# Expert routing by scattering token rows into per-expert slots in DRAM, instead of lists of token numbers

## The chip, the cores and the metric

The kernel runs on one core of one Trainium2 chip. The metric is the device time of one launch in microseconds (us). Three runs of the kernel before took 1784.22, 1785.23 and 1790.99 us, so the median is 1785.23 us.

## The reference, cut to what matters

One inference step of a two-layer hybrid model for 384 tokens (128 context tokens, 256 latent tokens) of 1024 numbers each, all in fp32. The first layer has a recurrent mixer and a dense SwiGLU. The second has attention and then a layer of 8 experts, inner width 2816, of which each token uses the two with the highest router score (`TOP_K` is 2):

```python
def moe(x, w_router_l, wg, wu, wd):
    logits = (x @ w_router_l).astype(jnp.float32)
    top_v, top_i = lax.top_k(logits, TOP_K)
    gates = jax.nn.softmax(top_v, axis=-1)
    combine = jnp.sum(jax.nn.one_hot(top_i, N_EXPERTS, dtype=jnp.float32) * gates[..., None], axis=-2)
...
    out = jnp.zeros_like(x)
    for e in range(N_EXPERTS):
        out = out + combine[..., e:e + 1] * swiglu(x, wg[e], wu[e], wd[e])
    return out
```

## The kernel before

Everything is one program with hand-placed semaphores: each engine has its own list of instructions, and a wait on a semaphore is the only order between engines. Tokens lie in three tiles of 128. `hn` is the normalised input of the expert layer (`hn_t` holds it turned, features on partitions).

**The rounds.** The expert layer runs as a loop of rounds (`one_round`). One round takes 128 rows of `hn` that belong to one expert, and that expert's whole weights, which SyncE's queue (SP) brings as 36 units of up to 1 MB each (`unit_fill`, L637), twelve units ahead. For precision each weight unit is split into a high part (`unit_high`, ScalarE, L1080, tile `e_hi`) and the rest (`unit_low`, VectorE, L1467, tile `e_lo`), and TensorE multiplies three times (L1985 for gate and up, L1998 for down). There are 8 rounds, one per expert, and further rounds for experts that have more than 128 tokens. In this data there are nine. The round's 128 rows come into the tile `xg`, TensorE turns them (`turn_gathered`, L1639), ScalarE and VectorE make `e_x` from them (`turned_in`, L1108 and L1573), and the first product of the round waits for that.

**The routing, before the first round.** TensorE multiplies by the router (L1939) and turns `hn` back to token rows (24 turns, six PSUM banks). VectorE copies three of the six banks to `xn` (L1474), ScalarE the others (L1089), and ScalarE's queue stores the rows in the DRAM tensor `hn_rows` (L1092). VectorE finds the two highest scores of each token and builds a mask of token against expert (L1479 to L1489). TensorE multiplies the mask by triangular ones, which gives each token's rank within its expert and each expert's count (L1951, L1954). From the rank VectorE builds, for each expert and tile, a 128 by 384 matrix that has a one where the token has that rank (`slot_hot`, L1502), and TensorE multiplies it by the token numbers (L1963): the result is a list of token numbers by slot. Between these, VectorE makes the list of rounds (`over`, L1515 to L1540) and data for the last round (`last_row`, `last_at`, L1542 to L1546), and then the index table `idx_all` (L1550 to L1556). Then it signals `route_ok`. GpSimd (POOL), which waits for `route_ok`, copies the first column of the table and issues an indirect load of 128 rows of `hn_rows` into `xg` (L727, L730).

**The buffers.** `slot_hot` lies where units 2 to 5 of `e_hi` come to lie. So only units 0 and 1 of the first round are split before the routing, and units 2 to 5 after `route_ok`.

**The end of a round.** POOL stores the round's result in the DRAM tensor `y_rows` (L754), 384 slots per expert, which it has filled with zeros during the dense layer (L715, started when the second weight step there is through). In the last round's time POOL loads each token's two results from `y_rows` by index (L763) and adds them up. The last round's own result stays on chip and is added by a product with a one-hot matrix that POOL builds from `last_at` (L742, L745).

## Time and profile before

| | |
|---|---|
| median of 3 runs | 1785.23 us |
| profiled execution, first to last instruction (its span) | 1790.6 us |
| TensorE (PE) busy | 1668.6 us, 93% |
| VectorE (DVE) busy | 1105.1 us, 62% |
| ScalarE (ACT) busy | 906.0 us, 51% |
| GpSimd (POOL) busy | 157.6 us, 9% |
| moved by DMA | 466.01 MB |
| chain that ended last | PE 82%, DVE 8%, issue 5%, ACT 4%, DMA 1% |

The profiler reports no other time for the profiled execution than its span. How to read the profile: a busy share is an average over stages with different limits. The change lies in one stage, between the last work on `hn` and the first product of the first round (about 850 to 902 us after the start), so that stage is read on its own below. In a timeline row the columns are the start in us, the duration in us, the engine (SPq, POOLq and so on are an engine's queue), the line, the operation, the tile written and the tiles read, the shape, the number of instructions merged into the row, and in brackets the idle time before it and what ended that. "issue" is time in which the engine waited for nothing that the profile shows.

### The profile page before, as it was taken

What the parts mean: (1) busy time and instruction counts of PE and PEld (TensorE: products, weight loads), DVE (VectorE), ACT (ScalarE), POOL (GpSimd) and SP (SyncE); (2) the same over time, 40 slices, a digit from 0 to 9 for tenths busy, and PEclk for the clock granted to TensorE, in tenths of its full rate; (3) what the DMA queues carried; (4) which work ended last, traced back from release to release, by engine and by line L of the source; (5) the groups of instructions that cost most, each with busy time, mean ns of one, the idle gap of its engine ahead of it and who ended that gap; (6) DMA issues with size and microseconds to landing.
All of it is one profiled execution on the core that took longest, in us unless ns stands there. A gap on an engine that the chain in (4) does not pass through costs nothing.

```text
span 1790.6 us, 21381 instructions
## 1 busy us (share of the span) xinstructions
PE 1668.6 (93%) x7972; PEld 1307.6 (73%) x7972; DVE 1105.1 (62%) x1035; ACT 906.0 (51%) x954; POOL 157.6 (9%) x101
## 2 busy tenths in 40 slices
PE   4999988999996899998689999999999999999996
PEld 2455546888886899774678888888888888888774
DVE  1324135333324622542677989889798979797996
ACT  3251124223324222312266868777777768686863
POOL 2000000100000200000030000000000000000383
PEclk8999999999998899999589999999999999999998
DMA  9978942853233533303378999999999999999991
GB/s 351 326 254 323 334 161 83 288 196 128 64 137 83 131 104 111 114 1 113 131 276 300 392 353 394 374 366 387 355 394 347 395 347 396 346 397 346 395 366 47
DMA packets 240527, 466.01 MB, mean 260 GB/s; under 512 B 29148, under 2 KB 72376, under 8 KB 240472
## 3 DMA queue, kind: packets, MB, share of 16 engines
q1 hardware_dynamic: 227808, 435.19, 67.7%
q0 software_dynamic: 6304, 22.12, 3.4%
q10 hardware_dynamic: 6360, 7.94, 1.3%
q8 instruction: 38, 0.62, 0.1%
q14 instruction: 17, 0.14, 0.0%
HBM read 447.35 MB, written 17.86 MB: 260 GB/s over the span
## 4 chain that ended last, share of the span: by engine, by line
PE 82%; DVE 8%; issue 5%; ACT 4%; DMA 1%; SPq 0%; DVEq 0%; ACTq 0%
PE ps L1985 26%; PE ps L1998 10%; PE ps L1764 10%; PE ps L1731 6%; PE ps L1781 5%; PE ps L1639 5%; DVE e_lo L1467 3%; PE ps L1820 3%; PE ps L1747 2%; PE ps L1921 2%; PE ps L1664 2%; ACT e_hi L1080 2%; PE ps L1858 2%; PE ps L1889 1%; PE ps L1840 1%
## 5 line engine op out<-in xcount | busy, mean ns | idle before, releaser
L1467 DVE TENSOR_TENSOR e_lo<-e_raw,e_hi 128x2048 fp32r<-128x2048 f32 (+1 forms) x324 | 695.2, 2170 | 107.3 <-ACT e_hi L1080 104.3
L1080 ACT ACTIVATE e_hi<-e_raw 128x2048 fp32r<-128x2048 f32 (+1 forms) x324 | 569.2, 1771 | 129.3 <-PE ps L1985 90.1
L1985 PE MATMUL ps<-e_hi,e_x 128*128 128x512 f32 (+1 forms) x1728 | 511.3, 376 | 7.1 <-DVE e_x L1573 7.1
L1985 PEld LDWEIGHTS ps<-e_hi,e_x 128*128 128x128 f32 x1728 | 316.4, 189 | 66.9 <-issue 10.8
L1985 PE MATMUL ps<-e_lo,e_x 128*128 128x512 f32 (+1 forms) x864 | 321.4, 372 | 0.0
L1998 PE MATMUL ps<-e_hi,e_h 128*128 128x512 f32 x792 | 223.5, 393 | 0.0
L1985 PEld LDWEIGHTS ps<-e_lo,e_x 128*128 128x128 f32 x864 | 163.3, 189 | 27.2
L1764 PE MATMUL ps<-split,hi_x 128*128 128x512 f32 (+1 forms) x576 | 172.1, 383 | 4.8 <-DVE lo_x L1344 4.8
L1998 PEld LDWEIGHTS ps<-e_hi,e_h 128*128 128x128 f32 x792 | 148.8, 190 | 30.2
L1998 PE MATMUL ps<-e_lo,e_h 128*128 128x512 f32 x396 | 122.9, 392 | 0.0
L1764 PEld LDWEIGHTS ps<-split,hi_x 128*128 128x128 f32 x576 | 103.9, 191 | 24.5 <-issue 5.2
L1731 PE MATMUL ps<-hn_t,ring 128*128 128x386 f32 x320 | 110.8, 499 | 1.4 <-DVE hn_t L1211 1.4
L1764 PE MATMUL ps<-split,lo_x 128*128 128x512 f32 (+1 forms) x288 | 108.9, 378 | 0.0
L1731 PEld LDWEIGHTS ps<-hn_t,ring 128*128 128x128 f32 x320 | 59.9, 192 | 55.5 <-issue 17.1
L1998 PEld LDWEIGHTS ps<-e_lo,e_h 128*128 128x128 f32 x396 | 74.9, 189 | 15.8
L1781 PE MATMUL ps<-extra_split,h_split 128*128 128x512 f32 x264 | 78.5, 397 | 0.7 <-DVE h_split L1370 0.7
L1333 DVE TENSOR_TENSOR split<-ring,split 128x1024 fp32r<-128x1024 f32 (+1 forms) x48 | 52.1, 1130 | 41.8 <-ACT split L957 41.8
L986 ACT ACTIVATE work<-ps 128x256 f32<-128x256 f32 (+1 forms) x36 | 13.2, 367 | 112.8 <-PE ps L1764 112.8
L1128 ACT ACTIVATE e_h<-ps 128x512 fp32r<-128x512 f32 (+1 forms) x54 | 30.5, 565 | 77.5 <-PE ps L1639 77.5
L1359 DVE TENSOR_TENSOR work<-work,ps 128x256 f32<-128x256 f32 (+1 forms) x36 | 14.3, 397 | 84.5 <-ACT work L986 84.5
L754 POOL DMA_DIRECT2D y_rows<-y_out x8 | 4.6, 578 | 676.8 <-ACT y_out L1139 676.8
L1764 PEld LDWEIGHTS ps<-split,lo_x 128*128 128x128 f32 x288 | 54.7, 190 | 10.6
(279 smaller groups left out, 1919.8 us busy)
## 6 DMA issues: line engine op xcount, KB each, us to landing
e_raw<-in_moe_w_gate_dram SPq DMA_DIRECT2D x90, 1024.0 KB, 11.0
e_raw<-in_moe_w_up_dram SPq DMA_DIRECT2D x90, 1024.0 KB, 11.4
e_raw<-in_moe_w_down_dram SPq DMA_DIRECT2D x90, 1024.0 KB, 11.0
ring<-in_w_mod_dram SPq DMA_DIRECT2D x36, 1024.0 KB, 7.0
mod_extra<-in_w_mod_dram SPq DMA_DIRECT2D x12, 1024.0 KB, 7.5
ring<-in_w_qkv_dram SPq DMA_DIRECT2D x6, 2048.0 KB, 8.9
ring<-in_w_in_dram SPq DMA_DIRECT2D x5, 2048.0 KB, 12.4
ring<-in_ffn_w_gate_dram SPq DMA_DIRECT2D x10, 1024.0 KB, 7.8
```

The costliest lines, as they stand in the source:

```text
L1080: act.activation(high_part(c), raw(c), ACT.Copy).then_inc(hi_ok, 1)
L1333: dve.tensor_tensor(low, raw, high.bitcast(F32), ALU.subtract).then_inc(lo_ok, 1)
L1467: dve.tensor_tensor(low_part(c), raw(c), high_part(c).bitcast(F32), ALU.subtract).then_inc(lo_ok, 1)
L1639: return pe.transpose(dst, src, ident[0:src.shape[0], 0:src.shape[0]])
L1664: ins = pe.matmul(ps[32 * k:32 * k + 32, 6 + b % 2, :], cond[:, n % 2 * 4 + k, :], mod_unit(n)[:, k, :], start=(n % 2 == 0), stop=(n % 2 = ...
L1731: ins = pe.matmul(ps[:, n % PB, 0:W], slab(f)[:, k, m * P:(m + 1) * P], hn_t[:, k, :], start=(k == 0), stop=(k == KC - 1))
L1747: ins = pe.matmul(ps[:, OUT_BANKS[3 * f + t], :], y_t[:, k, TOK[t]:TOK[t] + P], slab(F_OUT + f)[:, k, :], start=(i == 0), stop=(i == KC - 1))
L1764: ins = pe.matmul(ps[:, 0, 0:2 * w], xt(c_), split[:, j % 2, part, c_, 0:2 * w], start=(c_ == 0 and n == 0), stop=(c_ == KC - 1 and n == 2))
L1781: ins = pe.matmul(ps[:, 2 + 2 * k + hf, :], h_split[:, part, f, :], wt[:, f, hf * 512:(hf + 1) * 512], start=(j == 0 and f == 0 and i == 0 ...
L1820: ins = pe.matmul(ps[:, n % 6, 0:W], qk_split(n, part)[:, k, :], tokens[:, k, :], start=(k == 0 and i == 0), stop=(k == KC - 1 and i == 2))
L1985: ins = pe.matmul(out, e_x[:, xt, ci, :], wt[:, kk, :], start=(ci == 0 and m == 0), stop=(ci == KC - 1 and m == 2))
L1998: ins = pe.matmul(ps[:, 2 + hf, :], e_h[:, part, f, :], wt[:, ff, hf * 512:(hf + 1) * 512], start=(j == 0 and f == 0 and m == 0), stop=(j ...
```

## The change

The DRAM tensors `hn_rows` and `y_rows` become one, `e_rows`: 8 times 384 slots and 128 rows more. A token's slot with an expert is 384 times the expert's number plus its rank there. POOL writes every token's row of `hn` to its two slots with six indirect stores (three tiles, two choices each) and a round loads its 128 adjacent rows with a plain DMA. The one-hot matrices, the products by token numbers, the index table and the copies of its columns are left out, and so are the three stores to `hn_rows`. All slots have to be zero beforehand, so POOL zeroes 12.5 MB rather than 9 MB (1 MB is 2^20 bytes here). Rows of the last round hold `hn` and no result, so the loads at the end take a second index list (`pos_back`) that sends those tokens to zero rows.

```diff
+            slots = [e_rows[e * TILES * P:(e + 1) * TILES * P, :] for e in range(EXPERTS)]
+            for dst in (*slots, e_rows[EXPERTS * TILES * P:, :]):
...
+            pool.wait_ge(rows_zero, 16 * (EXPERTS + 1))
+            pool.wait_ge(pos_ok, 1)
+            for t in range(TILES):
+                pool.wait_ge(hk_ok, 2 * (t + 1))
+                for k in range(2):
+                    pool.indirect_dma_start(
+                        out=e_rows, out_offset=bass.IndirectOffsetOnAxis(ap=pos_i[:, 3 * k + t:3 * k + t + 1], axis=0),
+                        in_=xn_tok[:, t, :], in_offset=None,
+                    ).then_inc(scattered, 16)
+            pool.wait_ge(scattered, 16 * 2 * TILES)
+            pool.dma_start(xg[:, :], e_rows[0:P, :]).then_inc(gathered, 16)
             pool.wait_ge(route_ok, 1)
-            pool.wait_ge(hk_st, 16 * TILES)
-            gather(slice(0, 1), 1)
...
             with pool.Fori(0, last) as i:
-                gather(bass.ds(i + 1, 1), i + 2)
+                pool.dma_start(xg[:, :], e_rows[bass.ds(row_next, P), :]).then_inc(gathered, 16)
...
-            for u in range(2):
+            for u in range(4):
                 unit_high(u, 0)
             for n in range(6):
-                if n % 2:
-                    act.dma_start(hn_rows[t * P:(t + 1) * P, :], xn_tok[:, t, :]).then_inc(hk_st, 16)
+                act.wait_ge(hk_ps, n + 1)
+                act.activation(xn_tok[:, t, hf * 512:(hf + 1) * 512], ps[:, n, :], ACT.Copy).then_inc(hk_ok, 1)
             act.dma_start(fin_b[:, :], final_g.partition_broadcast(P)).then_inc(s_fin, 16)
+            for u in range(4, BLOCK):
+                unit_high(u, 0)
...
-            for u in range(2):
+            for u in range(4):
                 unit_low(u, 0)
-            for n in range(0, 6, 2):
-                dve.tensor_copy(xn_tok[:, t, hf * 512:(hf + 1) * 512], ps[:, n, :]).then_inc(hk_dve, 1)
...
+            ordered(dve.tensor_reduce(pos_f, picked, AX_X, ALU.add))
+            dve.tensor_copy(pos_i[:, :], pos_f).then_inc(pos_ok, 1)
...
             dve.sem_inc(route_ok, 1)
-            for u in range(2, BLOCK):
+            for u in range(4, BLOCK):
                 unit_low(u, 0)
             turned_in(1)
+            ordered(dve.tensor_reduce(last_row, flag, AX_X, ALU.add))
...
+            dve.tensor_copy(pos_back[:, :], pos_y).then_inc(back_ok, 1)
...
-            for t in range(TILES):
-                for b in range(t + 1):
-                    pe.matmul(ps[:, 7, t * 8:(t + 1) * 8], before if b == t else ones, mask[:, b, :],
-                              start=(b == 0), stop=(b == t))
+            pe.matmul(ps[:, 7, 0:24], before, marks, start=True, stop=False)
+            pe.matmul(ps[:, 7, 8:24], ones, marks[:, 0:16], start=False, stop=False)
+            pe.matmul(ps[:, 7, 16:24], ones, marks[:, 0:8], start=False, stop=True)
-            for e in range(EXPERTS):
-                pe.wait_ge(hot_ok, TILES * (e + 1))
...
-                        ins = pe.matmul(ps[:, 7, o:o + 2], slot_hot[:, e % 2, t, ch * P:(ch + 1) * P],
-                                        token_ids[:, t, :],
...
+            pe.wait_ge(hk_ok, 2 * TILES)
             turn_gathered(16)
+            pe.wait_ge(route_ok, 1)
```

Where the instructions stand. VectorE, from the mask on, before (`route` holds all the small routing tables, `split` is here the one-hot matrix):

```order
L1489 TENSOR_TENSOR route<-route 128x24
L1491 COPY route<-ps 128x24
L1492 CAST token_ids<-k_sb 128x6
L1494 COPY route<-ps 128x8
L1495 SCALAR_TENSOR_TENSOR route<-route 128x24
L1496 TENSOR_SCALAR route<-route 128x24
L1502 TENSOR_SCALAR split<-k_sb,route 128x384 x9
L1507 TENSOR_TENSOR route<-route,k_sb 128x24
L1502 TENSOR_SCALAR split<-k_sb,route 128x384 x3
L1510 TENSOR_TENSOR route<-route 128x24
```

and VectorE at the same place after:

```order
L1469 TENSOR_TENSOR route<-route 128x24
L1471 COPY route<-ps 128x8
L1472 TENSOR_TENSOR route<-ps,k_sb 128x24
L1475 TENSOR_TENSOR route<-route 128x24 x2
L1476 TENSOR_REDUCE route<-route 128x6
L1477 CAST pos_i<-route 128x6
L1481 MEMSET over 1x50
L1483 TENSOR_SCALAR got<-route 128x8 x2
L1484 SCALAR_TENSOR_TENSOR got<-k_sb,got 128x16
```

The slots (`pos_i`) now stand six rows behind the mask, ahead of the list of rounds, and the one-hot matrices are gone.

POOL at the first load of rows, before:

```order
L719 TENSOR_TENSOR work<-work,k_sb 128x6144
L724 TENSOR_LOAD over
L724 ISA x2
L727 COPY idx_now<-idx_all 128x1
L730 DMA xg<-hn_rows,idx_now 128x1024
L742 TENSOR_SCALAR vec_rows<-k_sb,small,route 128x128
L742 TENSOR_SCALAR got<-k_sb,small,route 128x128
L745 TENSOR_TENSOR vec_rows<-vec_rows,got 128x128
```

and POOL there after:

```order
L710 TENSOR_TENSOR work<-work,k_sb 128x6144
L718 DMA e_rows<-xn,pos_i 3200x1024 x6
L723 DMA xg<-e_rows 128x1024
L726 TENSOR_LOAD over
L726 ISA x2
L731 TENSOR_SCALAR vec_rows<-k_sb,small,route 128x128
L731 TENSOR_SCALAR got<-k_sb,small,route 128x128
L734 TENSOR_TENSOR vec_rows<-vec_rows,got 128x128
```

The six indirect stores stand ahead of the first load, and the wait for `route_ok` (with the register load from `over`) behind it.

VectorE just ahead of the first round, before:

```order
L1556 CAST idx_all<-work 128x16
L1558 CAST pos_i<-route 128x6
L1560 TENSOR_SCALAR route<-route 128x3
L1561 RECIPROCAL route<-route 128x3
L1562 TENSOR_TENSOR route<-route 128x3
L1467 TENSOR_TENSOR e_lo<-e_raw,e_hi 128x2048 x4
L1566 TENSOR_LOAD over
L1566 ISA x2
L1573 TENSOR_TENSOR e_x<-ps,e_x 128x512 x2
```

and VectorE there after:

```order
L1501 TENSOR_SCALAR over<-got 1x1
L1504 SCALAR_TENSOR_TENSOR got<-k_sb,got 128x16
L1453 TENSOR_TENSOR e_lo<-e_raw,e_hi 128x2048 x2
L1515 TENSOR_TENSOR e_x<-ps,e_x 128x512 x2
L1522 TENSOR_REDUCE small<-got 128x1
L1523 TENSOR_SCALAR small<-got 128x1
L1524 TENSOR_TENSOR small<-small 128x1
```

Two of the four splits have moved ahead of the routing, and the last round's data, the gate weights and the register load have moved behind `e_x`.

## Rows read from the trace of the kernel before

**Rows 1.** Busy time by window: us, then PE, PEld, DVE, ACT, POOL, clock, DMA
```profile
996.00:1092.00 96.00, 94.46 (x453) 78.71 (x452) 83.15 (x51) 71.74 (x54) 3.84 (x3) 1.00 1.01 375
```

**Rows 2.** Timeline of the routing, from the first splits to the ranks
```profile
851.85 4.49 DVE L1467 TENSOR_TENSOR e_lo<-e_raw,e_hi 128x2048 fp32r<-128x2048 f32 x2 [2.19 <-ACT e_hi L1080]
859.76 5.07 PE L1639 MATMUL ps<-k_sb,hn_t 128*128 128x128 f32 x24
...
864.92 0.17 DVE L1479 COPY route<-ps 128x24 f32<-128x24 f32 x1
...
867.47 0.18 DVE L1489 TENSOR_TENSOR route<-route 128x24 f32<-128x24 f32 x1
867.71 2.65 PE L1951 MATMUL ps<-route,k_sb 128*128 128x8 f32 x12 [2.87 <-DVE route L1489]
...
870.21 1.43 PE L1954 MATMUL ps<-route,k_sb 128*128 128x8 f32 x6
```

**Rows 3.** One line's instructions (one-hot matrices): ns min/median/max, first and last start
```profile
L1502 DVE TENSOR_SCALAR split<-k_sb,route x24: 409/415/421, 872.5 to 884.6; 128x384 fp32r<-128x384 f32 x24
```

**Rows 4.** Timeline: list of rounds, index table, first load, first product
```profile
880.34 0.10 DVE L1515 MEMSET over<- 1x50 int32 x1
...
886.93 0.23 DVE L1540 SCALAR_TENSOR_TENSOR work<-k_sb,work 128x16 f32<-128x16 f32 x1
...
889.81 0.17 DVE L1556 CAST idx_all<-work 128x16 uint32<-128x16 f32 x1
...
890.94 0.18 POOL L727 COPY idx_now<-idx_all 128x1 uint32<-128x1 uint32 x1 [273.25 <-DVEq L1557]
892.01 1.05 POOL L730 DMA_INDIRECT xg<-hn_rows,idx_now  x1 [0.89 <-POOL idx_now L727]
892.02 9.02 DVE L1467 TENSOR_TENSOR e_lo<-e_raw,e_hi 128x2048 fp32r<-128x2048 f32 x4 [1.24 <-ACT e_hi L1080]
...
896.63 1.94 PE L1639 MATMUL ps<-k_sb,xg 128*128 128x128 f32 x8 [10.17 <-DMA xg<-hn_rows,idx_now]
898.61 1.08 ACT L1108 ACTIVATE e_x<-ps 128x512 fp32r<-128x512 f32 x2 [1.23 <-PE ps L1639]
...
900.96 1.27 DVE L1573 TENSOR_TENSOR e_x<-ps,e_x 128x512 fp32r<-128x512 f32 x2
...
902.37 0.79 PE L1985 MATMUL ps<-e_hi,e_x 128*128 128x512 f32 x1 [3.79 <-DVE e_x L1573]
```

**Rows 5.** POOL's timeline in the last round: indirect loads of results
```profile
1708.74 2.77 POOL L763 DMA_INDIRECT got<-y_rows,pos_i  x1 [0.27 <-POOL x L772]
1711.82 1.82 POOL L763 DMA_INDIRECT got<-y_rows,pos_i  x1 [0.30 <-issue]
```

**Rows 6.** Windows, columns as in Rows 1 (clock share, DMA share, GB/s last)
```profile
893.00:896.40 3.40, 0.00 (x0) 0.00 (x0) 3.40 (x2) 3.40 (x3) 3.35 (x2) 0.50 0.51 157
872.00:875.00 3.00, 1.31 (x7) 1.35 (x7) 2.46 (x10) 0.00 (x0) 0.00 (x0) 0.50 0.96 391
865.00:867.50 2.50, 0.00 (x0) 0.00 (x0) 2.12 (x17) 0.47 (x1) 0.00 (x0) 1.00 0.96 382
902.30:905.30 3.00, 2.94 (x7) 2.36 (x8) 0.00 (x0) 0.00 (x0) 2.67 (x4) 0.50 0.00 0
```

**Rows 7.** DMA issues by tensor: size each and median us to landing
```profile
y_rows<-y_out POOLq DMA_DIRECT2D x8, 512.0 KB, 6.6
...
hn_rows<-xn ACTq DMA_DIRECT2D x3, 512.0 KB, 3.2
```

**Rows 8.** Issue to landing of POOL's nine zeroing stores (L715), min/median/max
```profile
DMA to landing us min/median/max: 5.7/18.6/29.0
```

**Rows 9.** Dense layer: issue of an up block, its use, landing times (L596)
```profile
338.09 7.65 SPq L596 DMA_DIRECT2D ring<-in_ffn_w_up_dram  x1
...
DMA to landing us min/median/max: 10.1/10.2/27.8
...
379.61 3.89 ACT L957 ACTIVATE split<-ring 128x1024 fp32r<-128x1024 f32 x4
```

222 lines of the change are left out of this document (83 added, 139 removed).

## The prediction

> **What bounds the kernel now.** I first read the busy time by window. In a whole round TensorE is busy 94.46 of 96 us at a clock share of 1.00 [rows 1], so the nine rounds run at TensorE's pace, and each round's DMA is asked for by TensorE's progress. What a change saves ahead of the first round therefore moves all rounds forward by as much, and a change inside a round saves nothing unless it is on TensorE. Then I read the stretch ahead of the first round in order of time. TensorE ends its turns of `hn` at 859.76 + 5.07 = 864.83 and the ranks at 870.21 + 1.43 = 871.64 [rows 2]. From there to 889.98 VectorE builds 24 one-hot matrices [rows 3], the list of rounds and the index table [rows 4]. POOL issues the first load at 892.01, TensorE has the rows at 896.63 after 10.17 us of idling, and the first product of the first round starts at 902.37 [rows 4]. That start is the point that I forecast.
>
> **VectorE ahead of the ranks.** Two more splits (4.49 / 2 = 2.25 us each [rows 2]) come ahead of the scores and three copies go to ScalarE. VectorE is at 851.85 + 4 x 2.25 = 860.9 then, and starts on the scores 4.0 us earlier than 864.92 [rows 2]. The way from there to the mask took 867.65 - 864.92 = 2.7 us, and now has two operations fewer (0.2 each), so the mask is there at 863.2. TensorE gets to it at 864.83 only, since its turns stand ahead: that, and not VectorE, is now late. ScalarE has six copies rather than three and two more splits, and must have the splits done before its first bank. Its own first two feed VectorE's from 851.85 on, so it is ahead of VectorE all the way. Cover: the turns. Without them these moves would cost up to 3 us.
>
> **The ranks.** Six small products (12 records, 2.65 us) become three; the counts (1.43 us) stay [rows 2]. At the old pace that is 2.65 / 2 + 1.43 = 2.8 us, ending at 867.7. But in 865.0 to 867.5 the granted clock share was 1.00, against 0.50 later [rows 6], with TensorE idle there, after its turns. On that level of 2.4 GHz the products could take half, ending at 866.3. I take 867.2, between the ends. Seven small VectorE operations follow (0.18 us and a gap of 0.03 each [rows 2]; one overlaps): 1.2 us, so the slots are known at 868.4 (867.5 to 868.9). The rows of `hn` are copied by then: TensorE's turns end at 864.83 and ScalarE trails them.
>
> **Six scatters.** POOL takes between 0.27 us [rows 5] and 0.9 us (889.98 to 890.94, with a register load [rows 4]) to start after a wait. I take 0.4, so 868.8. The trace shows no indirect store, so I price it by the indirect loads of the same 512 KB. An issue takes 1.05 us when nothing is in its way [rows 4] and 1.82 to 2.77 us beside VectorE's splits, with 0.3 us between two [rows 5]. VectorE makes the list of rounds first (880.34 to 887.16, less six one-hot matrices of 0.415 us: 4.3 us [rows 3, 4]), till about 873, and then the last two splits, till about 877.5. So four scatters go free, 4 x 1.35 = 5.4 us, and two under splits, 2 x 2.6 = 5.2 us: the sixth is issued by 879.1. All free would be 875.6, all hindered at 2.77 us 887.9. The last lands 896.63 - 893.06 = 3.6 us behind its issue [rows 4]: 882.7. The engines' own bound: one load kept them busy for 0.51 x 3.40 = 1.73 us, and the gate and norm rows, which ScalarE asks for at the same time as before, for 0.96 x 3.0 = 2.9 us [rows 6]. From 1 us behind the first issue that is 869.8 + 6 x 1.73 + 2.9 = 883.1. I take 883.5 for all rows stored (879.2 to 891.5).
>
> On the issue beside the splits the rows show 1.05 against up to 2.77 us. The Trainium skill, "SBUF — State Buffer", section "A bandwidth-pool intuition that's wrong (but worth ruling out)", says that such an issue waits until VectorE lets go of the shared port. By that rule all of the new issues that meet a split wait for its end, which is the hindered price above, so it speaks against moving these rows from ScalarE's queue to POOL's. With every issue hindered the sum below would be 9 us later.
>
> **The load, and on to the first product.** Behind POOL's new wait for the six stores stand the load of `xg`, the register load and the one-hot matrices for the last round; TensorE, ScalarE and VectorE wait for the load, and nobody needs the others before the end. A plain load of 512 KB: 3.2 us on ScalarE's queue, 6.6 us on POOL's amid the weights [rows 7], and 5.7 us for 1 MB of POOL's with little beside it [rows 8]. I take 0.2 + 3.8 us, near the half of that last one, so 887.5 (882.6 to 898.3). From the rows in `xg` to the first product it was 902.37 - 896.63 = 5.7 us. In that VectorE was busy with splits until 901.04 although ScalarE's part was ready at 899.69, so it started 1.27 us late [rows 4]. The splits now end before, and the register load stands behind: 4.5 us. The first product starts at **892.0** (887.1 to 902.8), **10.4 us** earlier. TensorE's clock share was 0.50 in the first 3 us of the round [rows 6], after idling. It idles longer now, so I leave this term at 0, up to 1.5 us for as long again.
>
> **What costs nothing, and under what cover.** VectorE's last-round data and gate weights now stand ahead of its work in the round: 13 small operations and a register load, about 4 us. Its first work in the round is to split a unit six ahead, which waits until the first unit, 12 products, has been used. The first 3.0 us of the round held 7 products [rows 6], so that is some 4 to 5 us of cover, and five more units are split already. Without that cover it would cost those 4 us. POOL's one-hot matrices run in the first round and are wanted in the last. In the loop POOL's plain load replaces an index copy and an indirect load, some 60 us before TensorE wants the rows. Zeroing grows by 3.5 MB. At 391 GB/s [rows 6] that is 9.4 us more DMA in the dense layer. The slowest up block there landed at 338.09 + 27.8 = 365.9 and was used at 379.61 [rows 9], so 13.7 us hide it, with 4 to spare. SP's order does not change.
>
> **Sum.** 1790.6 - 10.4 = 1780.2 us of span. The profiled execution is 5.4 us above the median of the runs. Nothing in the stage explains that, so I take the same saving off the median: 1785.2 - 10.4 = **1774.8**. About 0.5% (8.9 us) is what a measurement of this kernel can tell from no change, so the forecast is faster by little more than that.
>
> **Rivals.** (a) Every scatter takes a store's whole 3.2 us [rows 7] before the next gets through: 868.8 + 19.2 = 888.0, then 8.5 us to the first product, 896.5, a gain of 5.9 and 1779.3. For it: nothing shows six POOL transfers in a row. Against it: the two loads of rows 5 were issued 3.1 us apart only because their issue was hindered. The Trainium skill, "DMA: Bandwidth & Descriptors", section "Anatomy of one DMA — SWDGE (gpsimd) path", gives 2.0 us + bytes / 436e3 for one transfer, 3.2 us for this size, and lays most of the 2.0 to the receipt of the write. No run here shows it for an indirect store.
> (b) Slower: stores to scattered rows of DRAM are slow and one behind the other. At 6.6 us each, POOL's landing time amid weights [rows 7], 868.8 + 39.6 + 8.5 = 916.9, which is 14.5 us later than now and 1799.7. It decides from (902.4 - 8.5 - 868.8) / 6 = 4.2 us each. For it: unknown operation, wait for all six. Against: POOL's nine zeroing stores were in flight together, the longest for 29.0 us [rows 8], so its stores do overlap.
> (c) The zeroing doesn't fit: an up block lands after 379.6 and TensorE stalls, by 3 us if the extra takes 17 us. A gain of 7.4, so 1777.8.
> (d) All issues free and the ranks at the high clock: 887.1, a gain of 15.3, 1769.9. For it: VectorE's list operations are short.
>
> **How the numbers follow.** Forecast 0.60, own range 1771 to 1779; (a) 0.17; (b) 0.07; (c) 0.06; (d) 0.10. Below 1776.3 lie (d) and three quarters of the forecast: faster 0.55. Above 1794.2 lies (b): slower 0.07. The rest, 0.38, is within 0.5%. The range is 1769 to 1784: it takes in (a), (c), (d) and most of the bounds, and leaves out (b) and the far end of the forecast's costs.
>
> **What would show it.** In the changed kernel: ranks end at 866 to 868; six indirect issues on POOL, 1 to 3 us each, from 869 on; the last by 879; DMA near its full rate between; `xg` there at 887 to 888; the first product at about 892; rounds of the same length; the up block of the dense layer in time. Wrong would be: issues of over 4 us, a long gap between the last issue and the load, a first product that starts on time but a first round that stalls.

## The result, and the profile after

The changed kernel takes 1768.8 us (median of four runs, 1766.6 to 1771.0); the kernel before took 1787.9 us beside it. The ratio is 0.9889, 95% interval 0.9867 to 0.9912: faster by 1.1%, or 19.1 us. A second time, as part of the experiments, it was 1769.4 against 1788.6 us (0.9897, 0.9878 to 0.9916). The forecast was a gain of 10.4 us and 1774.8; the range ended at 1769, so the measured 1768.8 lies just outside. The sign holds; the size does not, and a part of the mechanism is missing from the forecast. (The forecast stood on the 1785.2 us of three runs. Beside the changed kernel the median is 1787.9, so the gain is 8.7 us over the forecast and the time 6.0 under it.)

The profiled execution of the changed kernel spans 1768.0 us, 22.6 us less than the one of the kernel before. That is more than the medians differ, since parts of both kernels vary from one execution to the next, as the experiments show. So I read the stage first, by its own start and end.

TensorE's timeline of the stage (start, duration, in brackets the idle time before and what ended it), first the start of the router products in the kernel before, then the changed kernel:

```profile
850.12 9.80 PE L1939 MATMUL ps<-router,hn_t 128*128 128x8 f32 x48 [2.44 <-DVE hn_t L1211]
```

```profile
844.74 9.51 PE L1902 MATMUL ps<-router,hn_t 128*128 128x8 f32 x48 [2.29 <-DVE hn_t L1197]
854.10 5.36 PE L1602 MATMUL ps<-k_sb,hn_t 128*128 128x128 f32 x24
...
859.89 0.81 PE L1917 MATMUL ps<-route,k_sb 128*128 128x8 f32 x6
878.65 1.94 PE L1602 MATMUL ps<-k_sb,xg 128*128 128x128 f32 x8 [17.95 <-DMA xg<-e_rows]
883.17 0.79 PE L1935 MATMUL ps<-e_hi,e_x 128*128 128x512 f32 x1 [2.58 <-DVE e_x L1515]
```

The turns end at 859.46 and the ranks at 860.70. From the first router product to the first product of the first round the kernel before took 902.37 - 850.12 = 52.25 us (its end is in [rows 4]), the changed one 883.17 - 844.74 = 38.43: **13.8 us less**. TensorE's one long wait grew from 10.17 us [rows 4] to 17.95, but the 18 us of one-hot matrices and tables between the ranks and the index table (871.64 to 889.98, [rows 2 to 4]) are gone.

VectorE in the same stretch:

```profile
846.47 8.90 DVE L1453 TENSOR_TENSOR e_lo<-e_raw,e_hi 128x2048 fp32r<-128x2048 f32 x4 [2.19 <-ACT e_hi L1072]
855.29 0.17 DVE L1460 COPY route<-ps 128x24 f32<-128x24 f32 x1
...
857.44 0.18 DVE L1469 TENSOR_TENSOR route<-route 128x24 f32<-128x24 f32 x1
...
861.70 0.17 DVE L1477 CAST pos_i<-route 128x6 uint32<-128x6 f32 x1
...
866.80 4.50 DVE L1453 TENSOR_TENSOR e_lo<-e_raw,e_hi 128x2048 fp32r<-128x2048 f32 x2
881.75 1.29 DVE L1515 TENSOR_TENSOR e_x<-ps,e_x 128x512 fp32r<-128x512 f32 x2 [10.45 <-ACT e_x L1092]
```

Four splits are through at 855.37, the mask at 857.62, before TensorE gets to it; the slots are known at 861.87. POOL from there on:

```profile
862.76 1.05 POOL L718 DMA_INDIRECT e_rows<-xn,pos_i  x1 [244.92 <-DVE pos_i L1477]
864.12 0.97 POOL L718 DMA_INDIRECT e_rows<-xn,pos_i  x1 [0.30 <-issue]
865.39 0.95 POOL L718 DMA_INDIRECT e_rows<-xn,pos_i  x1 [0.30 <-issue]
866.65 0.95 POOL L718 DMA_INDIRECT e_rows<-xn,pos_i  x1 [0.31 <-issue]
867.91 2.01 POOL L718 DMA_INDIRECT e_rows<-xn,pos_i  x1 [0.30 <-issue]
870.22 1.89 POOL L718 DMA_INDIRECT e_rows<-xn,pos_i  x1 [0.30 <-issue]
874.77 0.58 POOL L723 DMA_DIRECT2D xg<-e_rows  x1 [2.66 <-DMA e_rows<-xn,pos_i]
```

Four issues of 1 us, 0.3 us apart, then two of 2.01 and 1.89 us: exactly those that start while one of the two splits of 866.80 runs. (The fourth started 0.15 us ahead of the first split and was not held.) The splits take 2.29 us each, so the first ends at 869.09 and the second at 871.30; the fifth issue ends 0.83 us behind the one, the sixth 0.82 us behind the other. This is the answer to [rows 5]: an issue that starts under a split is held to the end of that split, and then takes another 0.8 us. The Trainium skill ("SBUF — State Buffer", section "A bandwidth-pool intuition that's wrong (but worth ruling out)") says that a DMA which POOL issues waits until VectorE lets go of the shared port; the trace agrees with its 0.83 and 0.82 us. POOL's wait for the stores ends 2.66 us behind the last issue.

The stores' landing times, and the busy time of the engines there (us, PE, PEld, DVE, ACT, POOL, clock, DMA share, GB/s), to compare with [rows 6] and [rows 7]:

```profile
DMA to landing us min/median/max: 4.3/4.4/4.7
```

```profile
862.80:866.00 3.20, 0.00 (x0) 0.00 (x0) 2.89 (x10) 2.38 (x3) 2.59 (x3) 0.50 1.02 419
866.00:869.00 3.00, 0.00 (x0) 0.00 (x0) 2.75 (x5) 0.00 (x0) 2.39 (x3) 0.50 1.00 404
869.00:872.00 3.00, 0.00 (x0) 0.00 (x0) 2.29 (x2) 0.00 (x0) 2.70 (x2) 0.50 0.88 356
883.20:886.20 3.00, 3.00 (x7) 2.42 (x8) 1.89 (x12) 0.03 (x1) 0.41 (x1) 0.50 0.00 0
```

The DMA engines are full at first (1.02, 419 GB/s) and nearly so in the last 3 us of the issues (0.88, 356 GB/s). No scatter takes over 4.7 us from its issue on. The last row is the first 3 us of the first round: seven products at the low level of 1.2 GHz (0.50), as before [rows 6].

### The profile page after: what moved, and what is told of

Same layout as the page of the kernel before. It is cut to its first block, busy times and chain, and to the rows that moved or that the text cites. A ratio compares the mean times of both kernels' runs of the same rounds, so it can differ in the third digit from the quotient of the medians.

```text
span 1768.0 us, 21257 instructions
## 1 busy us (share of the span) xinstructions
PE 1650.9 (93%) x7918; PEld 1291.5 (73%) x7918; DVE 1086.9 (61%) x999; ACT 908.5 (51%) x957; POOL 144.5 (8%) x98
## 4 chain that ended last, share of the span: by engine, by line
PE 85%; DVE 6%; issue 4%; ACT 3%; DMA 1%; POOL 0%; SPq 0%; DVEq 0%; ACTq 0%; POOLq 0%
PE ps L1935 28%; PE ps L1948 11%; PE ps L1727 11%; PE ps L1694 6%; PE ps L1744 5%; PE ps L1602 5%; PE ps L1783 3%; PE ps L1710 2%; PE ps L1627 2%; PE ps L1884 2%; DVE e_lo L1453 2%; PE ps L1821 2%; ACT e_hi L1072 2%; PE ps L1852 1%; PE ps L1803 1%
## 5 line engine op out<-in xcount | busy, mean ns | idle before, releaser
L978 ACT ACTIVATE work<-ps 128x256 f32<-128x256 f32 (+1 forms) x36 | 13.2, 367 | 112.4 <-PE ps L1727 112.4
L746 POOL DMA_DIRECT2D e_rows<-y_out x8 | 4.3, 541 | 685.6 <-ACT y_out L1125 599.2
```

## The experiments

Names: `a_` is made from the changed kernel, `b_` from the kernel before. "Stage" is the time from the first router product to the first product of the first round. "End of the last round" is the start of the first of the products with the one-hot matrix (L2041 before), counted from VectorE's last `e_x` step. The runs a_twice, a_oldfront, a_late, a_actload, a_warm, a_noload and b_again were executed once each, so I read their rows and not their times.

**Two operations of POOL that vary: b_cut, a_cut.** Between the two profiled executions 5.4 us lie ahead of the stage, where the change touches little. In the kernel before, POOL's one add over the attention bias, TensorE and VectorE stand like this:

```profile
604.26 13.43 POOL L719 TENSOR_TENSOR work<-work,k_sb 128x6144 f32<-128x6144 f32 x1 [267.87 <-DMA work<-in_rpb_dram]
```

```profile
604.55 14.22 DVE L1389 TENSOR_TENSOR extra_split<-ring,extra_split 128x1024 fp32r<-128x1024 f32 x1 [3.38 <-ACT extra_split L1011]
```

```profile
618.83 0.69 PE L1820 MATMUL ps<-hi_x,extra_split 128*128 128x386 f32 x1 [3.09 <-DVE extra_split L1389]
```

The split of attention weights that began 0.29 us behind the add took 14.22 us, not 1.23, and TensorE waited 3.09 us for it. From the first of these attention products to the first of the value products behind them it took 79.2 us, against 75.1 in the changed kernel. (The section of the Trainium skill named above says that of POOL and VectorE one fully blocks the other; the 14.22 us agree.) In the changed kernel the add began later against the splits and held one that is needed later; TensorE waited 0.5 us:

```profile
606.89 12.04 DVE L1375 TENSOR_TENSOR ring_split<-ring,ring_split 128x1024 fp32r<-128x1024 f32 x1 [0.53 <-ACT ring_split L1003]
```

The edit, for both kernels:

```diff
-            outside = k_sb[:, C_NEG:C_NEG + GRID_W].unsqueeze(1).to_broadcast([P, HEADS * 6, GRID_W])
-            pool.tensor_tensor(bias, bias, outside, ALU.add).then_inc(bias_ok, 1)
+            outside = k_sb[:, C_NEG:C_NEG + GRID_W].unsqueeze(1).to_broadcast([P, 6, GRID_W])
+            for h in range(HEADS):
+                part = bias[:, 6 * h:6 * h + 6, :]
+                pool.tensor_tensor(part, part, outside, ALU.add).then_inc(bias_ok, 1)
```

> The kernel before, with POOL's one add over the attention bias (13.4 us) made in 16 parts of one head each; the result is the same. Theory (phase): of the 22.6 us between the two profiled executions, 13.9 us come from the changed stage and the rest, 5 us before it and 3.4 us in the last round, from which VectorE split meets an operation of POOL on two SBUF inputs. In the kernel before, a split of the attention weights took 14.2 us beside that add, and TensorE waited 3.1 us for it and ran at the low clock behind. In parts, no split should take over 3 us and TensorE's 3.1 us wait go: 3 to 5 us faster than the kernel before, about 1781 to 1784. Rival (the change itself shortens the stages ahead, by something other than this add): splits may get shorter, but the time stays within 1.5 us of the kernel before.

Measured: 1784.4 us against 1786.6 for the kernel before (0.999, 0.997 to 1.001): the time can't tell it from no change, so neither the 3 to 5 us of the theory nor the rival is shown by it. The rows tell more: no attention split takes over 2 us, TensorE's wait is gone, and the attention products take 74.4 us rather than 79.2. But the gain is one over the early pairing alone: in b_again, where the whole add held a later split, they take 74.9.

```profile
607.46 1.88 DVE L1391 TENSOR_TENSOR extra_split<-ring,extra_split 128x1024 fp32r<-128x1024 f32 x1 [3.38 <-ACT extra_split L1013]
...
611.31 1.94 DVE L1391 TENSOR_TENSOR ring_split<-ring,ring_split 128x1024 fp32r<-128x1024 f32 x1 [0.53 <-ACT ring_split L1013]
```

> The changed kernel, with POOL's add over the attention bias in the same 16 parts; the result is the same. Phase theory: in its profiled execution the long add held a split that TensorE wanted only 0.5 us after it was ready, so little is to be had: 0 to 1.5 us faster, 1767 to 1769, and 15 to 18 us below the kernel before in the same parts (13.9 us from the stage, the rest from the last round). Rival: the distance to the kernel before in parts stays 19 us or more.

Measured: 1767.1 us (0.9893 of the kernel before, 0.9859 to 0.9927), 17.3 us below b_cut, inside the 15 to 18 of the phase theory. It is 1.7 us below the changed kernel, but that time stands beside a kernel before of 1787.9 us and this one beside 1786.6; the ratios (0.9889 and 0.9893) show no difference.

**The last round's adds left out: b_cut_noadd, a_cut_noadd.** In the last round POOL collects the results and makes five operations on two buffers for each token tile, beside VectorE's splits.

```diff
-                for k, v in enumerate((a, b)):
-                    ordered(pool.tensor_scalar(v, v, w12[:, k, t:t + 1], None, ALU.mult))
-                ordered(pool.tensor_tensor(a, a, b, ALU.add))
-                ordered(pool.tensor_tensor(a, a, gate_b[:, min(t, 1), :], ALU.mult))
-                pool.tensor_tensor(x[:, t, :], x[:, t, :], a, ALU.add).then_inc(summed, 1)
-                pool.wait_ge(summed, t + 1)
+                pool.sem_inc(summed, 1)
```

> The kernel before with the bias add in parts and without POOL's five operations per token tile on the collected rows in the last round (the experts' results are collected but not added, so the output lacks most of the expert layer; all rounds run as before). Phase theory: no split of the last round takes over 2.4 us beside POOL, TensorE's waits for hidden values in the last round fall from 5.6 us to about 1, and the time falls by a further 4 to 7 us: 1775 to 1780. Rival: falls by less than 2 us.

> The changed kernel with the same two edits (bias add in parts; collected rows not added, so the output lacks most of the expert layer). Phase theory: what is left between the two kernels is the stage alone: 12.5 to 15.5 us below the kernel before with the same two edits, near 13.9; the ends of the two last rounds then differ by as much as the first products of the first rounds, within 0.7 us. Rival (the rounds or the dense stages gain too, by the plain loads or otherwise): 17 us or more.

Measured: 1778.1 and 1764.0 us, **14.0 us apart**. The kernel before is 6.3 us faster than with b_cut's edit alone (4 to 7 were expected). So with both of POOL's disturbances out, what is left is about the stage, near the 13.8 of its rows. The last rounds end 95.7 us behind `e_x` in both, with no split over 2.3 us. The second half of the expectation missed: the first products lie 15.3 us apart in the two traces (13.3 in the stage, 2.0 ahead of it), the ends 12.9. The rounds between give 2.4 us back; a_noload asks why.

**What the scatters cost: a_twice.**

```diff
-                for k in range(2):
+                for k, to in ((0, e_rows), (0, f_rows), (1, e_rows), (1, f_rows)):
                     pool.indirect_dma_start(
-                        out=e_rows, ...
+                        out=to, ...
-            pool.wait_ge(scattered, 16 * 2 * TILES)
+            pool.wait_ge(scattered, 16 * 4 * TILES)
```

> The changed kernel with every scatter made twice, the second time into another DRAM tensor that nobody reads: 12 scatters of 512 KB rather than 6. In the changed kernel six issues took 9.35 us in all (0.95 to 1.05 us each and 0.30 between, two of 1.9 to 2.0 beside splits), and the load was issued 2.66 us behind the last. Theory (issue bound: POOL's issuing sets the pace, the DMA engines keep up): six more free ones at 1.26 us, so the load is issued 7 to 8.5 us later behind the first scatter, still 2.5 to 3 us behind the last issue, and the first product as much later. Rival 1 (engines bound, the prediction's term: 1.73 us of all engines per 512 KB and 2.9 us of other rows): the load 12 x 1.73 + 2.9 + 1.0 = 24.7 us behind the first scatter rather than 12.0, so 12 us later. Rival 2 (each scatter a whole store of 3.2 us in series): 19 us later.

```profile
868.43 1.05 POOL L719 DMA_INDIRECT e_rows<-xn,pos_i  x1 [250.50 <-DVE pos_i L1478]
...
889.21 0.58 POOL L724 DMA_DIRECT2D xg<-e_rows  x1 [3.88 <-DMA f_rows<-xn,pos_i]
```

```profile
DMA to landing us min/median/max: 3.5/4.4/4.6
```

```profile
q0 software_dynamic: 1008, 3.67, 84.6%
```

Measured: the load is issued 889.21 - 868.43 = 20.78 us behind the first scatter rather than 12.01, so 8.8 us later; the issues account for 7.55 of it, and 3.88 rather than 2.66 us pass behind the last. Six more scatters cost 1.46 us each, far from 3.2 or 6.6, and the 8.8 us lie well under the 12 of rival 1. The theory is not shown either: 8.8 and 3.88 us lie above its 7 to 8.5 and 2.5 to 3. The last six are issued 1.26 us apart, but the first of them lands 3.5 us behind its issue and the last 4.5, so the engines fall behind by 0.2 us at each. The last row is the POOL queue in the 11 us from 878 on: packets, MB, and their share of the engines. It moved the bytes of seven scatters, so each took 0.846 x 11 / 7 = 1.33 us of the engines. So POOL's issuing (1.26 us) and the engines (1.33 us) set nearly the same pace, the engines the slower one. (Ahead of the stage this execution has the other pairing: POOL's bias add held the early attention split, 14.18 us, and TensorE waited 3.0 us. The program there is the changed kernel's, so that wait is no property of the kernel before.)

**The order ahead of the scores, undone: a_oldfront.**

```diff
-            for u in range(4):
+            for u in range(2):
                 unit_low(u, 0)
+            for n in range(0, 6, 2):
...
+                dve.tensor_copy(xn_tok[:, t, hf * 512:(hf + 1) * 512], ps[:, n, :]).then_inc(hk_dve, 1)
```

and likewise on ScalarE (two splits ahead, three copies), with units 2 to 5 behind the list of rounds.

> The changed kernel with the work ahead of the scores as in the kernel before: two splits and three copies of token rows on VectorE, the other four splits behind the list of rounds. Merged rank products, scatters and plain loads stay. Theory (the moved splits and copies gain what the trace of the changed kernel shows: scores start 4 us ahead of TensorE's turns' end, and the last two splits alone meet the scatters): VectorE gets to the scores only at the turns' end, so the ranks end 2 to 3 us later against the first router product (15.9 us in the changed kernel, 18 to 19 here), and four splits meet the scatters rather than two, 1 us for each: the first product 3.5 to 5.5 us later against the first router product (38.3 us in the changed kernel, 42 to 44 here). Rival (TensorE's turns hide the order, as the old scores started just at the turns' end): under 1 us later.

```profile
860.40 0.17 DVE L1466 COPY route<-ps 128x24 f32<-128x24 f32 x1
```

```profile
871.50 2.01 POOL L720 DMA_INDIRECT e_rows<-xn,pos_i  x1 [0.30 <-issue]
873.81 1.90 POOL L720 DMA_INDIRECT e_rows<-xn,pos_i  x1 [0.30 <-issue]
878.35 0.58 POOL L725 DMA_DIRECT2D xg<-e_rows  x1 [2.64 <-DMA e_rows<-xn,pos_i]
```

Measured: VectorE gets to the scores at 860.40, when the turns end. The stage takes 40.55 us, 2.1 more than the 38.43, and the ranks end 2.1 us later against the first router product (18.1 us; 14.5 to 16.0 in the executions with the new order). From the first scatter to the first product it takes the same 20.4 us. The first half holds: the moved splits and copies are worth 2.1 us. The second does not: still only two issues are held, since the splits start when the list of rounds is through, whatever their number, and by then four issues are out.

**Splits out of the issues' way: a_late.** VectorE's splits of units 4 and 5 stand behind `turned_in(1)`.

> The changed kernel with VectorE's last two splits (units 4 and 5) moved from ahead of its part of the first round's rows to behind it. Theory (a split of VectorE holds an issue of POOL: 1.9 to 2.0 us rather than 0.95): all six issues are free, 6 x 1.26 = 7.3 us from first start to last end rather than 9.35, the load and the first product 2.0 us earlier behind the ranks; the two splits run under the first 48 products, and the first round is not longer. Rival 1 (the issues are slow for another reason): no change. Rival 2 (the splits come late for TensorE): the first round is 2 us longer.

```profile
870.34 0.95 POOL L718 DMA_INDIRECT e_rows<-xn,pos_i  x1 [0.30 <-issue]
875.18 0.59 POOL L723 DMA_DIRECT2D xg<-e_rows  x1 [3.88 <-DMA e_rows<-xn,pos_i]
```

Measured: all six issues take 0.95 to 1.05 us, 7.36 us in all rather than 9.35. But the load is issued 11.25 us behind the first scatter rather than 12.01: 0.8 us gained, not 2.0. The load goes out 3.88 us behind the end of the free last issue, and 2.66 behind the end of the held one. Counted from the start of the last issue it is 4.84 and 4.55: a held last issue costs next to nothing, only the one before it delays the others. The first round is not longer (97.8 us from `e_x` to `e_x`; 97.2 to 98.4 in the other executions of the changed kernel and its variants, those of a_warm and a_best aside), so rival 2 did not come.

**The first load from another queue: a_actload.** ScalarE waits for the six stores and asks for `xg`, on a semaphore of its own.

> The changed kernel with the first round's load of 128 rows asked for by ScalarE's queue rather than POOL's, behind the same six scatters. In the changed kernel the first turn of the rows started 3.9 us behind POOL's issue. Theory (the load's own time is the transfer and its receipt, and POOL adds the making of the descriptors): 0.5 to 1.5 us earlier, near the 3.2 us that ScalarE's stores of this size took in the kernel before. Rival: no change within 0.3 us, or later, since ScalarE wakes later than POOL.

Measured: from the first scatter to the turn of the rows 879.67 - 864.50 = 15.17 us, rather than 878.65 - 862.76 = 15.89: 0.7 us earlier, inside the expectation. The load goes out 0.3 us sooner behind the first scatter (11.73 rather than 12.01) and lands 3.29 rather than 3.75 us behind its issue. Where nothing behind the ranks was edited, the 15.89 is 15.84 to 15.91 us in four executions and 16.4 in a fifth (a_again).

**The low clock at the first product: a_warm.**

```diff
...
+            spare = by_k(high_part(0))
+            for n in range(60):
+                pe.matmul(ps[:, 4, :], spare[:, 0, 0:P], spare[:, 1, :], start=True, stop=True)
             turn_gathered(16)
+            for n in range(8):
+                pe.matmul(ps[:, 4, :], spare[:, 0, 0:P], spare[:, 1, :], start=True, stop=True)
```

> The changed kernel with 60 products of 128 x 512 (operands at hand, results not used) behind the ranks and 8 more behind the turns of the first rows, where TensorE waits 17.9 and 2.6 us. In the changed kernel the granted clock share is 0.50 in the first 3 us of the first round (7 products in 3.0 us, later 15), as in the kernel before. Theory (the low clock there comes from the wait before, and the forecast's term of 0 to 1.5 us for it is a cost that both kernels pay): with TensorE kept busy the share is 1.00 from the first product on, and the 20th product of the round comes 1.5 to 2 us earlier behind the first one. Rival (something else holds the first products): 7 products in 3 us again.

```profile
884.30:887.30 3.00, 3.00 (x14) 2.42 (x13) 1.49 (x10) 0.00 (x0) 0.81 (x1) 0.93 0.00 0
```

Measured: 14 products in the first 3 us at a clock share of 0.93, rather than 7 at 0.50: nearly all of it at 2.4 GHz rather than 1.2. From the first scatter to VectorE's `e_x` of the second round it is 114.35 us rather than 116.31, 2.0 us less (116.3 to 117.4 in the executions of the changed kernel with no edit there). So the low clock costs some 2 us behind the long wait, and the kernel before, with its 7 products in 3 us [rows 6], had it too. Not all of it need reach the end: the last round of this execution ended at 100.0 us.

**The load in the loop: a_noload.** POOL's load of the next round's rows is left out.

> The changed kernel with POOL's load of the next round's rows left out of the loop: every round works on the rows of the first, so the expert layer's result is not the reference's. In five profiled executions of the changed kernel and its variants rounds 3 to 8 take 95.75 to 95.95 us each, in three of the kernel before and its variants 95.66 to 95.70. Theory (the plain load in the loop, its making or its traffic, costs those 0.2 us): 95.65 to 95.70 here. Rival (the program's other length or layout does, at the turn of the loop): 95.75 to 95.95 again.

Measured: 95.90, 95.79, 95.97, 95.66, 95.67 and 95.82 us. Neither as short throughout as before nor as long throughout. But a_warm, which keeps the load, has rounds of 95.67 to 95.70 us. So the load alone is not the cause. The difference arises where the loop turns: TensorE idles for VectorE's `e_x` for 0.6 us rather than 0.4. That it goes with the place of TensorE's code is an argument, and no run shows it alone.

**Does the kernel before vary by itself: b_again.**

> The kernel before, unchanged, for a second profiled execution. Theory (its time varies by which split meets POOL's long bias add and POOL's adds in the last round, from one execution to the next): the stage from the first router product to the first expert product takes 50 to 52.5 us again, while the stage of the attention products takes 74 to 76 or 79 to 80 us, and the last round from its first VectorE step on rows to the last product 103 to 110 us, in any pairing. Rival (these parts are fixed by the program): 79.2 and 109.6 us again, within 0.5.

```profile
603.21 1.23 DVE L1389 TENSOR_TENSOR extra_split<-ring,extra_split 128x1024 fp32r<-128x1024 f32 x1 [3.39 <-ACT extra_split L1011]
...
607.06 12.93 DVE L1389 TENSOR_TENSOR ring_split<-ring,ring_split 128x1024 fp32r<-128x1024 f32 x2 [0.53 <-ACT ring_split L1011]
```

```profile
603.28 14.49 POOL L719 TENSOR_TENSOR work<-work,k_sb 128x6144 f32<-128x6144 f32 x1 [267.95 <-DMA work<-in_rpb_dram]
```

Measured: the stage takes 50.66 us and the attention products 74.9, against 52.25 and 79.2 in the first execution. Here the add started 0.07 us behind the early split, which took 1.23 us, and held a later one for which TensorE hardly waits. So that part is chance, and the rival (79.2 us again) is out. The last round ends 103.6 us behind `e_x`, against 104.8 (to the last product, as the expectation counted, 108.4 and 109.6): here the two executions differ by little.

**POOL's start in the last round: b_delay, b_cut_delay.** The last round ends 104.8 and 103.6 us behind `e_x` in the kernel before, 99.8 in the changed one. `e_x` and the first product of the end, before and after:

```profile
1667.86 1.28 DVE L1573 TENSOR_TENSOR e_x<-ps,e_x 128x512 fp32r<-128x512 f32 x2
1772.66 1.10 PE L2041 MATMUL ps<-y_out,xg 128*128 128x512 f32 x2 [0.96 <-DVE y_out L1605]
```

```profile
1650.17 1.28 DVE L1515 TENSOR_TENSOR e_x<-ps,e_x 128x512 fp32r<-128x512 f32 x2
1750.02 1.10 PE L1992 MATMUL ps<-y_out,xg 128*128 128x512 f32 x2 [0.96 <-DVE y_out L1568]
```

POOL's collecting starts at 12.5 us in the one and 13.8 in the other. VectorE's six splits run there (all rows here up to the edit: two of the kernel before, then one of the changed kernel, then one of b_cut):

```profile
1669.18 13.52 DVE L1467 TENSOR_TENSOR e_lo<-e_raw,e_hi 128x2048 fp32r<-128x2048 f32 x6
```

```profile
1680.38 0.97 POOL L763 DMA_INDIRECT got<-y_rows,pos_i  x1 [7.13 <-issue]
...
1690.11 6.84 POOL L769 TENSOR_SCALAR got<-got,route 128x1024 f32<-128x1024 f32 x2 [6.59 <-DMA got<-y_rows,pos_i]
```

```profile
1663.97 1.90 POOL L755 DMA_INDIRECT got<-e_rows,pos_back  x1 [8.19 <-issue]
...
1675.24 8.52 POOL L761 TENSOR_SCALAR got<-got,route 128x1024 f32<-128x1024 f32 x2 [6.65 <-DMA got<-e_rows,pos_back]
```

```profile
1678.34 3.10 POOL L765 DMA_INDIRECT got<-y_rows,pos_i  x1 [7.17 <-issue]
```

In the kernel before the first load slips in just ahead of the sixth split (the fifth ends about 1680.4) and is issued in 0.97 us; in the changed one it comes 1.3 us later against the splits and is held for 1.90. All that follows shifts by some 3 us against the splits, and the last three splits of the round take 5.4 us rather than 8.9 as POOL then scales rows and does not yet add them. The kernel before stands on the edge here. In b_cut, where nothing of the last round was edited, the first load started 12.53 us behind `e_x` rather than 12.52, met the sixth split, was held for 3.10 us, and the round ended at 98.2 us. So the kernel before has the quick end in some of its executions by chance; all ten executions of the changed kernel and its variants with the adds start the load at 12.6 to 13.9 us and end at 98.0 to 100.1. Where the 1.3 us come from is not settled: the last store of a round goes out 0.26 us later behind `e_x`, and POOL idles 8.19 rather than 7.13 us behind it. To move the start alone, in the kernel before:

```diff
             pool.wait_ge(gb_ok, 32 * 4)
+            ordered(pool.memset(got[:, 0, :], 0.0))
+            ordered(pool.memset(got[:, 1, :], 0.0))
```

> The kernel before with two fills of POOL's two row buffers put ahead of its collecting loads in the last round, so that these start some us later; the result is the same. In five profiled executions in which the first of these loads is issued in 1.0 us, from 12.4 to 12.5 us behind the last round's first VectorE step on rows, or is held longer (start 12.5 to 13.9, up to 16.0), the end of the round comes 103.6 to 104.8 us behind that step in the two quick ones (the kernel before, both times) and 98.0 to 100.1 us in all held ones (one variant of the kernel before, all of the changed kernel). Theory (POOL's start a little later in the last round, by the changed program, is worth 4 to 6 us, whatever the stage gains): the first load starts 1 to 4 us later here, the end comes at 98 to 101 us, and the median falls by 3 to 6 us, to 1781 to 1785. Rival (the end of the last round is set by something else in the changed program): 103.6 to 104.8 us again, time within 1.5 us of the kernel before.

```profile
1684.25 1.72 POOL L765 DMA_INDIRECT got<-y_rows,pos_i  x1 [0.27 <-POOL got L761]
```

Measured: the first load starts 1.4 us later against `e_x` (13.9 us), the round ends at 97.4 us, and the median falls from 1788.6 to 1785.1 (0.9974, 0.9956 to 0.9991). **More work on POOL makes the kernel faster.** The theory holds, at the edge of its bounds (98 to 101 us, 1781 to 1785).

> The kernel before with POOL's bias add in 16 parts and with the two fills ahead of the collecting loads; the result is the same. With both parts that vary set as in the changed kernel with the add in parts (1767.1), what is left is the stage less the longer rounds: theory 1778 to 1781, 11 to 13.5 us more than that kernel. Rival (the changed kernel gains elsewhere too): over 1783.

Measured: 1780.2 us (0.9947, 0.9932 to 0.9963), 13.1 more than a_cut's 1767.1. The two stand beside kernels before of 1788.6 and 1786.6 us; counted from these they lie 10 to 11 us apart, at the lower end of the expectation or just under it. About the stage, less the longer rounds, is what is left, and the rival (over 1783) did not come.

**The changed kernel again: a_again.**

> The changed kernel, unchanged, for more times and a second profiled execution. Theory: the stage from the first router product to the first expert product takes 37 to 38.5 us; the end of the last round comes 98 to 100 us behind its first VectorE step on rows; the median is 1766 to 1771, 17 to 20 us under the kernel before of the same call, of which 13 are the stage, 4 to 6 the last round, less 1.6 for rounds longer by 0.2 us. Rival (the first profiled execution was a lucky one): a stage of over 40 us, or a last round of over 103.

Measured: 1769.4 us (0.9897). The last round ends at 98.1 us. The stage takes 38.95 us, 0.5 above the expected span, still short of 40. Its scatters landed 4.8 to 5.9 us behind their issue, later than in the first execution.

**A faster version: a_best.** The changed kernel with a_cut's, a_late's, a_actload's and a_warm's edits.

> The changed kernel with four edits together, the result unchanged: bias add in 16 parts, the last two splits behind the first rows, the first load by ScalarE's queue, and products that keep TensorE busy before the first round. By the rows of the single edits: 0.8 us for the late splits, 0.7 for the load, 1.5 to 2 for the clock, and 0 to 5 for the bias add, by which split it would have met (1.7 by the medians of the runs). Theory: these add up, 3 to 6 us less than the changed kernel's 1768.8, so 1763 to 1766. Rival (what is gained ahead of the last round is lost in it, since POOL's adds then meet other splits): 1767 to 1769.

Measured: 1765.8 us (1761.9 to 1767.2), 0.9866 of the kernel before (0.9846 to 0.9886). Its stage takes 35.23 us, and so 3.2 less than the changed kernel's; 1.7 of this lies between the first scatter and the first product, 1.5 ahead of the ranks, where a_cut has it too. It is the fastest with the full result, 3 us below the changed kernel by the medians, and 0.9866 of the kernel before against 0.9889 and 0.9897. The last round ends at 100.1 us, so part of the gain may be lost there, as the rival said.

## Why the prediction was right or wrong

**Two steps failed.** The larger is the sentence that a change inside a round saves nothing unless it is on TensorE: the last round stood in no term of the sum and gave 3.5 to 5.2 us. The other is the price of a scatter in the engines' time, 1.73 us where the trace shows 1.30, which made the stage 2.7 us too long. The steps of the forecast, one by one:

**The bound** is right: rounds of 95.7 to 95.9 us before and after, and what was saved ahead of them moved them forward. What failed is the sentence that a change inside a round saves nothing unless it is on TensorE. In the last round POOL starts later by the changed program, always behind the start of VectorE's sixth split. Through the splits that follow this is 4 to 7 us against those executions of the kernel before whose first load goes out just ahead of that split (b_delay). POOL's collecting stood in no term of the sum.

**VectorE ahead of the ranks** is right: the scores started at 855.29, 4.2 us ahead of the turns' end, and the mask was in time. Undone, this part costs 2.1 us (a_oldfront).

**The ranks**: forecast 2.4 us behind the turns, measured 1.24 (859.46 to 860.70). Counted from the first router product, the ranks end at 16.0 us rather than 17.1. It was below the near end of the bounds: the three products ran behind the turns without a pause. (By the forecast's own terms these bounds are 866.2 and 867.6, 0.1 us less than it says.)

**Six scatters.** The wake took 0.9 us, not 0.4. The issues are as forecast: four free, two held, 9.35 us from first to last rather than 10.3. What failed is the storing: I took 883.5, 14.7 us behind the first issue, since the engines' own bound was 1 + 6 x 1.73 + 2.9 us. The load went out 12.0 us behind it. The 1.73 came from a window of an indirect load at 0.51 of the engines' time. In the 13 us from 862 on the POOL queue's packets took 59.8% of the engines and ScalarE's 24.6%:

```profile
q0 software_dynamic: 864, 3.15, 59.8%
q10 hardware_dynamic: 345, 1.22, 24.6%
```

3.15 MB are the bytes of six scatters (6 x 128 rows of 4 KB), so a scatter takes 0.598 x 13 / 6 = 1.30 us of the engines, not 1.73, and ScalarE's rows 3.2, near the 2.9. With these the forecast's own bound is 1 + 6 x 1.30 + 3.2 = 12.0 us, as measured. That it is exact is luck, since the engines were at 0.88 in the last 3 us of the issues; but a price that is 0.43 us too high for six scatters is 2.6 us, nearly all that was missed here. A row that the forecast had before it gives the lower price: in 872 to 875 of [rows 6] the engines moved 391 GB/s at 0.96, which is 1.29 us for 512 KB. Whether the 1.73 was higher because the engines were half idle or because it was an indirect load, no run shows. (Of the other sums, every issue hindered would have been 868.8 + 6 x 3.07 - 0.3 + 3.6 = 890.5, 7 us later than 883.5 and not 9.) Rivals (a) and (b) fall with it: a_twice gives 1.46 us per scatter where they had 3.2 and 6.6. (d) was half right: the ranks came early, but two issues were held.

**The load and the first product** are right: 3.9 us from issue to turn (forecast 4.0), 4.5 from there to the first product (4.5), the clock 0 on balance (7 products in 3 us before and after). **The zeroing** is right: the dense layer's products take 283.9 us rather than 284.2, so rival (c) did not come.

**The stage as a whole**: the forecast had it end 41.9 us behind the first router product, and it took 38.4. The ranks give 1.1 us of this, the scatters with the wait behind them 2.9, and POOL's slower wake takes 0.5 back.

**The rounds**: forecast 0. Summed over the eight to the last `e_x`, six executions of the kernel before and its variants take 767.5 us on average, four of the changed kernel 768.8: 1.4 us given back. The cause is open (a_noload).

**The sum again.** Over six executions with the old stage and five with the new one untouched, the stage takes 51.2 and 37.9 us: 13.2 rather than 10.4. (It varies by 2 us in either kernel, 50.3 to 52.3 and 36.9 to 39.0.) The last round: 104.2 against 99.0 in two executions each of the unedited kernels, 5.2; with b_cut counted among the one and the eight variants with the adds among the other, 102.2 against 98.7, 3.5. The rounds: -1.4. Together 15.3 to 17.0 of the 19.1 to 19.3 us. The remaining 2 to 4 us would be the bias add: it held the early split, for 4.3 us, in two of three executions of the kernel before with the whole add, and in one of eight with the changed one. b_again and a_twice show that either kernel can have either pairing. Whether the change makes the early one rarer is open; the counts are too small. By these counts it would be 2.3 us.

**The base** held a trap too: I said that nothing in the stage explains why the profiled execution was 5.4 us above the median. A reason stood 250 us earlier, in the 14.22 us split: of the 7.3 us between the two profiled executions of the kernel before, 4.3 are the attention products.

## What to carry to other kernels

Where two engines hold each other up, price the phase between them, not only the work: find the places where an operation of POOL meets a row of VectorE's, and ask what a shift of 1 us there does. A delay can gain. And a bandwidth bound taken from one window holds for that window's traffic: take it from a window with the same kind of transfer and with the engines full.

## What the runs showed of the hardware

- An indirect store of 128 rows of 4 KB: 0.95 to 1.05 us of POOL's time, 0.30 us between two, landed 4.3 to 4.7 us behind its issue (3.5 to 5.9 over all executions). Back to back it took 1.30 to 1.33 us of the engines, at up to 419 GB/s. Started under a VectorE split, the issue took 1.89 to 2.01 us.
- One POOL add of two operands in SBUF held a VectorE split of two such operands for all of its 13.4 us (14.22 rather than 1.23). In 16 parts the add took 19.5 to 20.6 us, and no split over 2.1.
- 68 products of no use ahead of the first round brought TensorE's clock there from 0.50 to 0.93 and gained some 2.0 us behind the first scatter.
